# The inverse deviation of four layer norms: ScalarE's root against an integer seed and three refining steps on VectorE

### What does this kernel compute?

```python
def _layer_norm(x, g, b):
    xf = x.astype(jnp.float32)
    mu = jnp.mean(xf, axis=-1, keepdims=True)
    var = jnp.mean(jnp.square(xf - mu), axis=-1, keepdims=True)
    return ((xf - mu) * lax.rsqrt(var + LN_EPS) * g.astype(jnp.float32) + b.astype(jnp.float32)).astype(x.dtype)

def _swiglu(x, w_gu, w_down):
    g, u = jnp.split(x @ w_gu, 2, axis=-1)
    return (jax.nn.silu(g) * u) @ w_down

...
    for l in range(DEPTH):
...
        x = _layer_norm(ALPHA * x + y, ln_g[l, 0], ln_b[l, 0])
        x = _layer_norm(ALPHA * x + _swiglu(x, ffn_w_gu[l], ffn_w_down[l]), ln_g[l, 1], ln_b[l, 1])
```

### What was edited?

`ln_root` is gone with its calls on ScalarE, and so is its semaphore. `ln_rstd` works on VectorE alone: it takes the bits of the variance as an integer, shifts them right by one, takes them from a constant, and refines this seed by three steps of three instructions each. Reciprocal and four instructions become eleven; the diagonal product behind them stays.

```diff
-             "var": NCH, "sd": NCH, "rstd": 6 * NCH, "diag": NCH, "bc": NCH,
+             "var": NCH, "rstd": 12 * NCH, "diag": NCH, "bc": NCH,
...
-            def ln_root(i, c):
-
-                s = ln[i]
-                act.wait_ge(*s.at("rstd", 6 * c + 1))
-                act.activation(crs[:, c * BPC:(c + 1) * BPC], cvar[:, c * BPC:(c + 1) * BPC], ACT.Sqrt).then_inc(s["sd"], 1)
-
...
                 first_gate(0)
                 ln_squares(i, 2, 0, 4)
-                ln_root(i, 1)
                 first_hidden(0)
                 ln_squares(i, 2, 4, 8)
                 ln_out(i, 1, 0, 4)
                 second_gate(0)
                 ln_out(i, 1, 4, 8)
-                ln_root(i, 2)
                 ln_out(i, 2, 0, 4)
                 first_gate(1)
...
-                dve.wait_ge(*s.at("sd", c + 1))
-                dve.reciprocal(crs[:, b], crs[:, b]).then_inc(s["rstd"], 1)
-                dve.wait_ge(*s.at("rstd", 6 * c + 2))
-                dve.tensor_tensor(ctmp[:, b], crs[:, b], crs[:, b], ALU.mult).then_inc(s["rstd"], 1)
-                dve.wait_ge(*s.at("rstd", 6 * c + 3))
-                dve.tensor_tensor(ctmp[:, b], ctmp[:, b], cvar[:, b], ALU.mult).then_inc(s["rstd"], 1)
-                dve.wait_ge(*s.at("rstd", 6 * c + 4))
-                dve.tensor_scalar(ctmp[:, b], ctmp[:, b], -0.5, 1.5, ALU.mult, ALU.add).then_inc(s["rstd"], 1)
-                dve.wait_ge(*s.at("rstd", 6 * c + 5))
-                dve.tensor_tensor(crs[:, b], crs[:, b], ctmp[:, b], ALU.mult).then_inc(s["rstd"], 1)
-                dve.wait_ge(*s.at("rstd", 6 * c + 6))
+                v, y, w = cvar[:, b], crs[:, b], ctmp[:, b]
+                dve.wait_ge(*s.at("rstd", 12 * c + 1))
+                dve.tensor_scalar(y.bitcast(I32), v.bitcast(I32), 1, None, ALU.logical_shift_right).then_inc(s["rstd"], 1)
+                dve.wait_ge(*s.at("rstd", 12 * c + 2))
+                dve.tensor_scalar(y.bitcast(I32), y.bitcast(I32), -1, 0x5f3759df, ALU.mult, ALU.add).then_inc(s["rstd"], 1)
+                for k in range(3):
+                    n = 12 * c + 3 + 3 * k
+                    dve.wait_ge(*s.at("rstd", n))
+                    dve.scalar_tensor_tensor(w, y, -0.5, y, ALU.mult, ALU.mult).then_inc(s["rstd"], 1)
+                    dve.wait_ge(*s.at("rstd", n + 1))
+                    dve.tensor_tensor(w, w, v, ALU.mult).then_inc(s["rstd"], 1)
+                    dve.wait_ge(*s.at("rstd", n + 2))
+                    dve.scalar_tensor_tensor(y, w, 1.5, y, ALU.add, ALU.mult).then_inc(s["rstd"], 1)
+                dve.wait_ge(*s.at("rstd", 12 * c + 12))
```

More of the change, by code:

```diff
@@ L1157, in proj @@
                 ln_squares(i, 0)
-                ln_root(i, 0)
                 ln_squares(i, 1, 0, 4)
@@ L1285, in _ @@
             first_v(0)
-            ln_root(1, 2)
             first_q(0)
@@ L1503, in _ @@
             ln_out(3, 1, 0, 4)
-            ln_root(3, 2)
             ln_out(3, 1, 4, 8)
@@ L2185, in ln_var @@
                 if c:
-                    pe.wait_ge(*s.at("rstd", 6 * c - 5))
+                    pe.wait_ge(*s.at("rstd", 12 * c - 11))
                 for j in range(c * BPC, (c + 1) * BPC):
@@ L2617, in _ @@
             out_rows(0)
-            pe.wait_ge(*ln[3].at("rstd", 6 * 2 + 1))
+            pe.wait_ge(*ln[3].at("rstd", 12 * 2 + 1))
             out_rows(1)
```

### What does the profiler show before the change?

How to read it: one execution, slowest core, us unless ns; L and a number is a source line. 1 busy time by engine, 2 the same in 40 slices (tenths; PEclk the granted TensorE clock), 3 DMA queues, 4 the chain that set the end, 5 groups by cost and what they waited for, 6 DMA issues and landing times.

```text
span 2766.4 us, 44115 instructions
## 1 busy us (share of the span) xinstructions
PE 2623.6 (95%) x16651; PEld 2561.5 (93%) x16651; DVE 1084.6 (39%) x2171; ACT 770.2 (28%) x1451; POOL 846.4 (31%) x501
## 2 busy tenths in 40 slices
PE   8999988999999999978999899989799999999996
PEld 8999988999999999968999788879799999999995
DVE  3222254422222222475255677743542222222227
ACT  2111034111111111143222667641511111111114
POOL 2222252222222222343322566634412121222224
PEclk9999999999999999989999899989899999999998
DMA  3111111111111111104478867721111111111111
GB/s 115 47 45 45 45 33 39 47 47 46 47 46 47 46 47 46 40 23 145 153 250 301 253 199 208 205 95 39 38 47 46 47 46 47 46 47 46 47 46 62
DMA packets 203056, 225.89 MB, mean 82 GB/s; under 512 B 13223, under 2 KB 168871, under 8 KB 201884
## 3 DMA queue, kind: packets, MB, share of 16 engines
q1 hardware_dynamic: 194748, 190.40, 22.6%
q0 software_dynamic: 8160, 33.30, 3.7%
HBM read 182.43 MB, written 41.26 MB: 81 GB/s over the span
## 4 chain that ended last, share of the span: by engine, by line
PE 80%; DVE 6%; DMA 4%; ACT 3%; issue 3%; POOL 2%; SPq 2%; DVEq 0%; POOLq 0%; ACTq 0%
PE ps L2149 25%; PE ps L2150 25%; PE ps L2151 25%; DMA ncb<-ccum 1%; DMA o_t<-oe 1%; PE ps L2487 1%; DVE x L1609 1%; PE ps L2472 1%; PE ps L2469 1%; DMA kp<-cache_k 1%; PE ps L2505 1%; PE ps L2504 0%; DVE ln_qb L1619 0%; DVE ln_qb L1617 0%; SPq L585 0%
## 5 line engine op out<-in xcount | busy, mean ns | idle before, releaser
L2149 PE MATMUL ps<-xh,whi 128*128 128x344 f32 x3264 | 1059.9, 325 | 47.8 <-POOL xl L792 21.3
L2150 PE MATMUL ps<-xl,whi 128*128 128x344 f32 x3264 | 1051.0, 322 | 0.0
L2151 PE MATMUL ps<-xh,wlo 128*128 128x344 f32 x3264 | 1050.3, 322 | 0.0
L757 POOL TENSOR_TENSOR wlo<-wraw,whi 128x1024 fp32r<-128x1024 f32 x196 | 467.7, 2390 | 1532.4 <-ACT whi L1081 1532.3
L2149 PEld LDWEIGHTS ps<-xh,whi 128*128 128x128 f32 x3264 | 619.9, 190 | 58.1 <-issue 21.0
L2150 PEld LDWEIGHTS ps<-xl,whi 128*128 128x128 f32 x3264 | 620.4, 190 | 0.8 <-issue 0.2
L2151 PEld LDWEIGHTS ps<-xh,wlo 128*128 128x128 f32 x3264 | 620.7, 190 | 0.0
L1081 ACT ACTIVATE whi<-wraw 128x1024 fp32r<-128x1024 f32 x196 | 206.8, 1056 | 1071.7 <-DMA wraw<-ffn_w_gu 610.0
L2149 PE MATMUL ps<-zh,whi 128*128 128x344 f32 x1440 | 470.0, 326 | 10.4 <-DVE zl L2110 5.4
L2150 PE MATMUL ps<-zl,whi 128*128 128x344 f32 x1440 | 465.8, 323 | 0.0
L2151 PE MATMUL ps<-zh,wlo 128*128 128x344 f32 x1440 | 464.0, 322 | 0.0
(11 more groups left out here) (242 smaller groups left out, 2328.5 us busy)
## 6 DMA issues: line engine op xcount, KB each, us to landing
wraw<-ffn_w_gu SPq DMA_DIRECT2D x88, 512.0 KB, 3.8
wraw<-ffn_w_down SPq DMA_DIRECT2D x44, 512.0 KB, 3.6
kp<-cache_k SPq DMA_DIRECT2D x32, 512.0 KB, 5.6
vp<-cache_v SPq DMA_DIRECT2D x32, 512.0 KB, 5.3
wraw<-a_w_in SPq DMA_DIRECT2D x24, 512.0 KB, 3.7
q_t<-hl POOLq DMA_DIRECT2D x8, 1024.0 KB, 4.7
v_t<-vst POOLq DMA_DIRECT2D x8, 1024.0 KB, 7.6
vhl<-v_t SPq DMA_DIRECT2D x16, 512.0 KB, 6.8
```

The source lines that it names most:

```text
L757: pool.tensor_tensor(narrow(wlo[:, s, :], cols), narrow(wraw[:, s, :], cols), f32(narrow(whi[:, s, :], cols)), ALU.subtract).then_inc(w_lo, 1)
L2149: pe.matmul(out, w_h, m_h, start=start, stop=False)
L2150: pe.matmul(out, w_h, m_l, start=False, stop=False)
L2151: return pe.matmul(out, w_l, m_h, start=False, stop=stop)
```

### What were the times without the change?

| what | value |
|---|---|
| median of three runs | 2768.6 us |
| the profiled execution, its own time | 2768.1 us |
| its span in the profile | 2766.4 us |
| TensorE busy (matmul) | 2623.6 us, 95% |
| VectorE busy | 1084.6 us, 39% |
| ScalarE busy | 770.2 us, 28% |
| GpSimd busy | 846.4 us, 31% |
| chain that ended last, by engine | PE 80%, DVE 6%, DMA 4%, ACT 3%, issue 3%, POOL 2% |

### What was predicted before the run?

TensorE was taken to bound the span, but to wait around the four norms for VectorE, ScalarE and GpSimd. About 1 us gained in two norms, about 3 us lost in two, less hidden groups: about +3 us, 2771.5 us, range 2765 to 2778.

### What happened to the run time?

The edit hardly moved the run time (+0.24%).

| | kernel before | changed kernel |
|---|---|---|
| median of 20 runs each | 2765.72 us | 2773.44 us |
| lowest and highest | 2760.48 to 2772.22 us | 2767.72 to 2781.72 us |
| span of the profiled execution | 2766.4 us | 2771.9 us |
| VectorE busy in it | 1084.6 us | 1103.5 us |
| ScalarE busy in it | 770.2 us | 751.5 us |

The changed kernel takes 1.0024 of the time of the kernel before, 95% interval 1.0015 to 1.0032: by 2765.7 us that is 6.6 us slower, 4.1 to 8.9 us.

A forecast was written before the change was run, and what follows sets the result against it.

The forecast's parts named there:

- Price of a step: In each inverse-deviation group: six more dependent VectorE steps at 0.19 us, 1.15 us per group, 13.8 us of VectorE in all.
- Collisions: In groups where GpSimd is busy: two-input VectorE products, nine instead of three, sometimes stretch; estimated 2 to 3 us a group.
- about 1 us gained each: First and third norm: less VectorE waiting and one or two table loads saved, against two groups at 1.2 to 2 us.
- about 3 us lost each: Second and fourth norm: no Silu between, root mostly hidden behind VectorE work, VectorE on the chain through two or three groups.
- The net: Over the four norms: +4 us, less a little for groups hidden behind other waits, so about +3 us.
- The other side: First and third norm: ScalarE's three to four 1.28 us loads each count, VectorE's steps hide; 2763 us; faster by over 0.2%: 0.12.

### Why was the prediction right in the main and where it was off?

The main cause of the loss: six more dependent VectorE steps in each of the twelve groups that work out the inverse deviation, one for each chunk of each norm; most of them stand on the path. The groups grew by 18.1 us in all, 13.9 us by the steps themselves and 4.2 us by small instructions that wait for a GpSimd instruction to end. What the missing root gives back is smaller: 8.8 us over the stretches around the four norms. With one refining step instead of three (as many small instructions as before) the kernel was 7.2 us faster than before, at 0.9974 of its time; with the root kept and two refining steps added it was 16.9 us slower, at 1.0061; the change, which does both, measured 1.0024, 6.6 us slower (4.1 to 8.9 us).

- **The time.** I forecast 2771.5 us, 2765 to 2778, with 0.62 on "within 0.2%". The median is 2773.44 us, in the range; the ratio of 1.0024 lies just beyond 0.2%, with an interval on both sides of that line. The direction was right. The net was too small: I forecast 3 us more, and 6.6 us were measured. That the time itself came within 2 us is in part luck, since I started from the median of three runs, 2768.6 us, and over 20 runs the kernel before takes 2765.72 us.
- **Price of a step.** I took six steps at 0.19 us, 1.15 us a group. The trace shows 0.193 us from start to start, and undisturbed groups grew from 0.98 to 2.13 us. Right.
- **Collisions.** I expected 2 to 3 us a group where GpSimd is busy. The second chunk of the first, third and fourth norm grew by 2.5, 2.2 and 3.1 us, that of the second norm by 1.8 us. Right for these; the first chunks of the first three norms, which met GpSimd before as well, grew by 0.5 to 1.2 us. The changed kernel's longest small product, 1.55 us, ends with GpSimd's sum of squares. With the running value in PSUM no refining instruction took more than 0.164 us, and the kernel went from 1.0024 to 0.9976 of the time before.
- **First and third norm, "about 1 us gained each".** Their stages (the stretch of the span around a norm, cut at the same matmul in both kernels) changed by +0.4 and -2.9 us, 2.5 us gained together. That is near the forecast in sum only, and partly by luck: the first gained nothing, and the forecast's own terms (2.3 to 3.6 us saved, two groups at 1.2 to 2 us each added) come out between 1.7 us lost and 1.2 us gained a norm. The reason held: putting the roots back unread, so that only ScalarE has the work, cost 2.2 and 4.9 us there and 0.6 us or less, up or down, in the other two.
- **Second and fourth norm, "about 3 us lost each".** This term was mis-sized: both stages grew by 6.5 us. In the fourth, the three groups grew by 5.4 us, all of it on the path: from group to group the same 13.6 and 9.0 us pass as before. Another 1.2 us arise ahead of its first group, where the granted clock of TensorE was 0.50 for 2.8 us in this execution and full in that of the kernel before; nothing ties that to the change. In the second, the groups grew by 3.4 us, and 3.0 us more arise behind the last one. What I left out there is TensorE's clock: it idles 4.14 instead of 1.69 us ahead of its last broadcast (of the third chunk's diagonal), the granted clock behind it is 0.50 instead of 1.00, and the rest of the stage takes 8.2 instead of 5.2 us. Over the stage the same 296 matmuls take 59.72 instead of 55.91 us.
- **The net.** By the stages of one profile each it is +10.5 us, not my +4 less a little for hidden groups; 1.2 of it is the low clock just named. The 6.6 us are from 20 runs of each kernel. Part of the gap lies outside the norms: the stretch between the second and the third norm, with the attention, took 693.8 us in the profile of the changed kernel and 700.0 us in that of the kernel before. Over the seven profiles taken it is 693.0 to 694.0 us in five, 700.0 and 703.1 us in two, in no order that follows the changes, so I take it for scatter. That attention gives back part of a late start is not excluded by these runs.
- **The other side.** I held it possible that ScalarE's loads count in full and VectorE's steps hide (2763 us). The first half is near the truth in size: the root's removal gave 8.8 us in the stages, at eleven steps as at five. The second half is wrong: three refining steps instead of one, six instructions more in each group, cost 19.3 us there.

### What carries over to other kernels?

A chain of small dependent instructions is priced by its count first: here 0.19 us a step of 86 x 4 elements, while the diagonal product on 86 times as many took 0.51 us. Undisturbed, 72 more steps are 13.9 us, and 12.7 us of them reached the ends of the stages (10.0 us by the whole launches). Before a table switch is traded for more VectorE steps, set the price of the steps in every group against the loads that lie on the chain; here the root cost ScalarE time in only two norms of four. Then look at what runs on GpSimd beside the chain: placing one operand of each product in PSUM gained about 13 us with the same number of instructions. With the second and third refining step left out as well, the kernel was 16.6 us faster than the one before the change, at 0.9940 of its time.

### What did the runs show of the hardware?

- A VectorE instruction on 86 x 4 elements with a median of 0.158 us took up to 1.548 us when it began under a GpSimd instruction, and ended with it. With one input in SBUF and one in PSUM the longest of 108 was 0.164 us, though over 40 of them began under one.
- Not only products of two SBUF tensors were held: the integer shift, with one input in SBUF, took up to 1.262 us from SBUF to SBUF in the changed kernel. With its output in PSUM the longest of twelve was 0.161 us, as the view of the tile `cvar` in the kernel with the value in PSUM shows:

```profile
L1627 DVE TENSOR_SCALAR ps<-cvar x12: 150/154/161, 383.1 to 2742.1; 86x4 int32<-86x4 int32 x12
```

  The Trainium skill, page "SBUF — State Buffer", section "Who interferes with whom", counts `tensor_scalar` among the operations that can take the pair of ports that VectorE shares with GpSimd, when their operands meet certain conditions; the 1.262 us agree. Not every small instruction from SBUF to SBUF was held: three reciprocals of the kernel before began under a GpSimd instruction, and the longest took 0.174 us.
- In the second norm a stall of TensorE was paid twice, as idle time and as a lower clock behind it. In the four profiles in which it idled 1.4 to 2.6 us ahead of the last broadcast, the granted clock was 1.00 in the 5 us behind, and the stage ended 5.2 us after its last group. In the three in which it idled 4.1 to 4.4 us, the granted clock was 0.50, and it took 8.1 to 8.2 us. A matmul of 344 columns then shows 0.49 instead of 0.32 us.
